# Two small loads on another queue, and half of the old rows of x loaded and split earlier

### What does this kernel compute?

```python
def conv_attn_mixer(h, w_in, ...):
    z = h @ w_in                       # h = rms_norm(x, g), 1024 features
    a_lin, a_gate, q, k, v = jnp.split(z, [...], axis=-1)
    a = a_lin * jax.nn.sigmoid(a_gate) # 512 channels
    a = causal_dwconv(a, conv_w, conv_b)
    ...
    o = chunked_rel_attention(q, k, v, qn_g, kn_g, rel_bias)
    return jnp.concatenate([a, o], axis=-1) @ w_out
```

### What was edited?

`params` and `live` are issued by ScalarE, ahead of its first work, and not by SyncE between pairs 1 and 2. SyncE issues the loads of old blocks 0 to 3 between pairs 4 and 5; blocks 4 to 7 stay behind pair 6. ScalarE splits old blocks 0 and 1 after the third of the four convolution gates, VectorE takes their low parts ahead of the fourth, `query_out(0)` goes ahead of `low(0)`, and `last_convs()` goes behind the last `old_low`.

```diff
             sp.dma_start(first[:, 1024:2048], wstream[0][:, 1024:2048]).then_inc(w_in[SLOT[0]], 16)
-            load(1)
-            sp.dma_start(par[:], params).then_inc(par_in, 16)
-            sp.dma_start(liveB[:], live.partition_broadcast(P)).then_inc(live_in, 16)
-            for n in range(2, T_K // 2 + 1):
+
+            def old_rows(i):
+                sp.dma_start(xr[:, 2 * i:2 * i + 2, :], xo[:, 2 * i:2 * i + 2, :]).then_inc(xold_in[i], 16)
+
+            for n in range(1, EARLY + 2):
                 load(n)
-            for i in range(4):
-                sp.dma_start(xr[:, 2 * i:2 * i + 2, :], xo[:, 2 * i:2 * i + 2, :]).then_inc(xold_in[i], 16)
+            old_rows(0)
+            old_rows(1)
+            for n in range(EARLY + 2, T_K // 2 + 1):
+                load(n)
+            old_rows(2)
+            old_rows(3)
             for n in range(T_K // 2 + 1, T_V // 2):
                 load(n)
...
+            act.dma_start(par[:], params).then_inc(par_in, 16)
+            act.dma_start(liveB[:], live.partition_broadcast(P)).then_inc(live_in, 16)
             act.preload_act_table_set(ROOTS)
...
             for m in range(CB):
                 sigmoid(m)
                 first_tap(m)
+                if m == 2:
+                    old_high(0)
+                    old_high(1)
             act.preload_act_table_set(ROOTS)
             split(0)
             split(1)
-            for m in range(KB):
+            for m in range(2, KB):
                 old_high(m)
...
             taps(8)
+            old_low(0)
+            old_low(1)
             glu_out(3)
             gated(3)
-            dve.wait_ge(glu, CB)
-            last_convs()
+            query_out(0)
             low(0)
             low(1)
-            query_out(0)
             query_out(1)
-            for m in range(KB):
+            for m in range(2, KB):
                 old_low(m)
                 if m in (2, 3):
                     query_out(m)
+            dve.wait_ge(glu, CB)
+            last_convs()
             taps(8)
             low(2)
```

### What does the profiler show before the change?

The page is one execution under the profiler, slowest core; times in us unless marked ns, Lnnn a source line. Parts: engine busy times, 40 slices in busy tenths (PEclk is TensorE's granted clock), DMA queues, the critical chain, the costliest instruction groups (busy, mean ns, idle before and its releaser), DMA issues.

```text
span 482.0 us, 9009 instructions; the slowest of 8 cores (478.5 to 482.0 us)
## 1 busy us (share of the span) xinstructions
PE 463.9 (96%) x3638; PEld 439.8 (91%) x3638; DVE 228.5 (47%) x676; ACT 164.1 (34%) x368; POOL 38.2 (8%) x79
## 2 busy tenths in 40 slices
PE   3899999999999999999999999999999999999997
PEld 3798997776798999999999999999999999999996
DVE  2459877777422422332233412445251565656553
ACT  4437643654242311111111331311232434434341
POOL 4000000000103930000000200000041000000000
PEclk9999999999999999999999999999999999999999
DMA  8899630412099999999999999999999799950001
GB/s 200 256 325 330 229 113 18 152 55 88 0 290 320 342 340 337 343 328 346 315 343 336 347 332 330 338 322 349 339 294 282 232 301 332 324 194 1 1 2 44
DMA packets 18330, 117.71 MB, mean 244 GB/s; under 512 B 2160, under 2 KB 2416, under 8 KB 5104
## 3 DMA queue, kind: packets, MB, share of 16 engines
q1 hardware_dynamic: 17568, 115.49, 72.7%
q10 hardware_dynamic: 720, 1.64, 1.1%
HBM read 116.59 MB, written 0.52 MB: 243 GB/s over the span
## 4 chain that ended last, share of the span: by engine, by line
PE 87%; DMA 4%; DVE 4%; ACT 3%; issue 1%; SPq 0%; DVEq 0%
PE ps L501 46%; PE ps L506 17%; PE ps L757 8%; PE ps L846 6%; DMA ring<-wstream 4%; PE ps L721 3%; DVE acc L1194 1%; PE ps L594 1%; PE ps L706 1%; PE ps L617 1%; PE ps L811 1%; PE ps L628 1%; DVE wl L1155 0%; DVE hn L1339 0%; ACT wh L909 0%
## 5 line engine op out<-in xcount | busy, mean ns | idle before, releaser
L501 PE MATMUL ps<-hn,ring 128*128 128x130 f32 (+2 forms) x1920 | 226.1, 275 | 1.5 <-issue 0.9
L501 PEld LDWEIGHTS ps<-hn,ring 128*128 128x128 f32 x1920 | 221.7, 191 | 4.0 <-issue 1.2
L1090 ACT ACTIVATE tC<-tG,par 128x132 f32<-128x132 f32 (+1 forms) x44 | 21.8, 496 | 120.5 <-DVE tG L1353 120.4
L1352 DVE TENSOR_TENSOR tG<-ps,rstdN 128x130 f32<-128x130 f32 (+1 forms) x44 | 12.9, 293 | 77.2 <-PE ps L501 77.1
L757 PE MATMUL ps<-hid,ring 128*128 128x130 f32 x352 | 42.8, 275 | 0.9 <-DVE hid L1383 0.9
L757 PEld LDWEIGHTS ps<-hid,ring 128*128 128x128 f32 x352 | 41.0, 191 | 1.1 <-issue 1.1
L1194 DVE SCALAR_TENSOR_TENSOR acc<-a,par,acc 128x132 f32<-128x132 f32 x120 | 33.7, 351 | 0.3 <-ACT acc L934 0.3
L501 PE MATMUL ps<-hf,ring 128*128 128x162 f32 (+1 forms) x128 | 20.7, 326 | 9.8 <-DMA ring<-wstream 9.8
L470 POOL TENSOR_TENSOR ssum<-ssum,sq 128x130 f32<-128x130 f32 (+1 forms) x21 | 13.3, 634 | 209.9 <-ACT sq L1073 209.0
L501 PEld LDWEIGHTS ps<-hf,ring 128*128 128x128 f32 x128 | 20.0, 216 | 10.1 <-DMA ring<-wstream 10.1
L846 PE MATMUL ps<-u,ring 128*128 128x130 f32 x256 | 28.8, 275 | 0.0
(11 more groups left out here) (197 smaller groups left out, 566.1 us busy)
## 6 DMA issues: line engine op xcount, KB each, us to landing
ring<-wstream SPq DMA_DIRECT2D x101, 1024.0 KB, 19.0
xr<-xo SPq DMA_DIRECT2D x4, 608.0 KB, 18.5
bm<-bias ACTq DMA_DIRECT2D x5, 320.0 KB, 2.9
ring<-wstream SPq DMA_DIRECT2D x2, 512.0 KB, 7.6
ringk<-wstream SPq DMA_DIRECT2D x1, 1024.0 KB, 19.5
ringv<-wstream SPq DMA_DIRECT2D x1, 1024.0 KB, 22.3
bm<-bias SPq DMA_DIRECT2D x3, 320.0 KB, 20.6
wspr<-wsp SPq DMA_DIRECT2D x1, 512.0 KB, 3.4
```

The source lines that it names most:

```text
L501: mm = pe.matmul(out, weights(n, half, k), src[:, k, c0:c1], start=k == 0, stop=k == KB - 1)
L1090: act.activation(tC[:, b % 2, 0:n + 2], tG[:, b % 2, 2:n + 4], ACT.Identity, scale=col(dw + 2), bias=col(dw + 3)).then_inc(g_tap2, 1)
```

### How long did it take before?

| | |
|---|---|
| time, median of 3 runs | 484.05 us (483.9 to 503.21) |
| the profiled execution: its time, and the span of its slowest core | 483.79 us, 482.0 us |
| spans of the eight cores | 478.5 to 482.0 us |
| TensorE matmul busy | 463.9 us, 96% of the span |
| VectorE, ScalarE, GpSimd busy | 228.5, 164.1, 38.2 us |
| TensorE idle before L501, put down to weights landing | 9.8 us in two waits, the longest 7.5 us |
| one load of two blocks of old rows (`xr<-xo`) | 608 KB, 18.5 us from issue to landing |
| `par<-params` | 189 KB, 12.0 us to landing |
| `liveB<-live`, broadcast to 128 partitions | 82 KB, 14.3 us to landing |

### Faster or slower?

About level: a run takes 0.42% more time than it did.

The change makes the kernel a little slower, far less than 2%: 1.0042 times the kernel before, 95% interval 1.0028 to 1.0056, which is 484.19 us against 486.2 us (484.19 x 1.0042). Timed once more beside two of the experiments the ratio was 1.0058, 1.0040 to 1.0077. The forecast was 484.3 us, 482.6 to 486.0 us.

What follows compares the result with a forecast made beforehand. The load queue, through the first key products' start, was taken to bound the kernel. 3.7 - 0.8 - (2.1 to 3.2) = +0.8 to -0.3, about +0.3 us on 484.05 us: 484.3 us, range 482.6 to 486.0 us.

Steps and rivals of the forecast that it cites:

- That the start of the first key products decides: Behind the first keys TensorE has hardly a gap, so their start, 39.57 us, counts; the load queue sets it.
- That 1.25 MB of old rows ahead of the key weights cost 3.7 us, less 0.8 us for the block split beforehand: Load queue: two 608 KB loads at 334 GB/s delay the key weights 3.7 us; the early low part saves 0.77 us.
- That the queue gets 2.1 to 3.2 us back when the small loads leave it: Load queue, 12 to 20 us: without parameters and broadcast mask, one or both traffic holes close, gaining 2.1 or 3.2 us.
- The hole: Load queue moving 159 and 246 GB/s from 12 to 20 us, against 334 GB/s later; closing both gains 3.2 us.
- That everything behind moves with TensorE, so that its own time stays as it was: Everything behind the first key products shifts with TensorE, so the sum, about +0.3 us, is the kernel's change.

### Why was the prediction wrong?

The forecast was 0.3 us for the change; measured were 2.0 us in the first timing and 2.8 us in the second. Two of its steps failed, a term of the sum that was mis-sized and a cost that was left out.

**That the start of the first key products decides: right, but not the whole of it.** In the traces of before and of the change, what follows the first 72 key products takes the same time on the slowest core: 482.0 - 39.57 - 12.75 = 429.7 us before, 485.7 - 40.57 - 15.54 = 429.6 us after. But the length of those 72 products was taken for fixed, and it isn't.

**That 1.25 MB of old rows ahead of the key weights cost 3.7 us, less 0.8 us for the block split beforehand: right within 0.4 us.** With only this part of the change, the slowest core's key weights were split from 38.15 us against 34.81 us, 3.3 us later (3.6 us in the mean of the eight cores), and the first key product came 2.5 us later. The way from the weights' landing to that product shortened from 4.76 to 3.9 us.

**That the queue gets 2.1 to 3.2 us back when the small loads leave it: mis-sized, and this is the first step that failed.** With only those loads moved the kernel was 0.8 us faster (ratio 0.9983, 0.9972 to 0.9993). The latest core's key weights were split 1.1 us earlier (33.7 against 34.8 us), but in the mean of the eight cores they were split 0.4 us later (33.2 against 32.8 us): the cores came closer together, and the queue as a whole got nothing back. The traffic from 12 to 20 us rose as forecast, to 329 to 345 GB/s on all cores. But the small rows then took time from the first rows of x and the first weights: from 4 to 12 us the cores moved 178 to 234 GB/s and no longer 242 to 271. The hole wasn't closed, it was moved to the front. TensorE's first product came at 8.2 to 10.0 us and not at 7.0 to 7.7 us. The Trainium skill, DMA: Bandwidth & Descriptors, section Issuing engines are not separate DMA queues, says that transfers issued by different engines interleave on the same 16 DMA engines; the fall of the traffic from 4 to 12 us agrees.

**That everything behind moves with TensorE, so that its own time stays as it was: wrong, and this is the second step that failed.** The prediction counted a later start and not what a longer wait does to the clock. In the trace of the kernel before, the wait ahead of the keys was at most 1.23 us and the granted clock stayed at 1.00. With the change it was 0.9 to 3.3 us; on five of the eight cores the granted clock then fell to 0.50, the 1.2 GHz level, and the next 72 products took 14.1 to 15.5 us instead of 12.7 us: 1.4 to 1.6 us more on four of them and 2.8 us on the slowest one. With TensorE kept at work through the wait by products of no use, the clock fell on no core, neither in the trace nor, by the cores' mean clock, in any of seven timed runs. That the wait brings the fall about is shown by this. What the fall costs rests on the traces, as the filling delayed the keys by 0.9 us itself: the ratio went from 1.0058 to 1.0040, and the two intervals overlap. The Trainium skill, TensorE: Matmul & The Clock Gate, Part 1, names two states of the array's clock gate, 1.2 GHz for idle and 2.4 GHz for busy; the granted clocks of 0.50 behind the wait and 1.00 otherwise agree.

**How much each made of the miss.** With the gain of the queue as measured on the latest core, the sum is 3.7 - 0.8 - 1.1 = +1.8 us for the first key product (traces: 41.1 against 39.6 us at the latest, 1.5 us), or 485.9 us, still in the range of 482.6 to 486.0 us. That leaves 0.2 us of the first timing and 1.0 us of the second for the falls of the clock; this share is a remainder and was not measured by itself. It is less than the 2.8 us of the traced core for two reasons: not every core meets both, and the kernel before has falls of its own. The cores' mean clock tells of one in 29 of its 39 timed runs of the two later timings, and those took 484.2 us against 483.0 us for the others. The trace that the prediction was read from shows none.

**The main cause of the measured outcome** is the second of the two loads of old rows put ahead of the key weights, 608 KB for blocks 2 and 3, of which nothing is split before the key weights. The prediction had its cost in the sum and expected the small loads to pay for it, which they did not. With this one load put back behind them, and everything else of the change kept, the ratio was 0.9990 (0.9980 to 1.0001) against 1.0058 (1.0040 to 1.0077) with it: 3.3 us. It acts in two ways. The key weights are split later, from 37.2 and not 35.4 us at the latest and 1.6 us later in the mean of the cores; and behind the longer wait the clock falls, on five cores of the trace with this load and on none without it, which costs 1.4 to 2.8 us on such a core. How the 3.3 us divide between the two is not shown. The rest of the change, the first load, the small loads and the moved work, together leave the time where it was.

### What carries over to other kernels?

Count every byte that is put ahead of the load that sets the next stage's start. Here each 608 KB put that load off by some 1.7 us (two of them 3.3 us on the latest core), and splitting the first block beforehand gave back only 0.86 us, so bytes used early did not pay for their place in the queue either. When a change makes TensorE wait longer in one place, look at the granted clock behind the wait as well: a wait of 3 us took up to 2.8 us more from the products behind it. Before a hole in the traffic is booked as a gain of a second queue, ask which transfers the moved packets will run beside. And compare the mean clock of the cores over all timed runs with that of the one trace: the trace of before showed no fall, most runs of the same kernel had one.

### What did the hardware show that was not expected?

**The clock falls on some cores and not on others behind the same wait.** Take four traces, thirty-two cores: the whole change, the same with one load put back, only the old rows moved, and only the small loads moved but issued later. No clock fell at the keys behind a wait of 1.93 us or less. Of twelve waits of 2.2 to 3.4 us, ten were followed by a fall and two, of 2.88 and 3.04 us, were not. In the first trace of the change a fall stood behind a wait of 1.88 us and another behind 2.81 us, and none behind 2.10, 2.35 and 2.86 us. What decides it is not shown. It isn't bound to the keys: with only the old rows moved, core 4 waited 2.64 us for weights up to 21.75 us, its clock stood at 0.50 from 22 to 24 us, and the next 32 products took 6.35 us; on the slowest core of before the same 32 took 4.68 us behind a wait of 2.35 us. Its key weights came late all the same (37.4 us), so that fall is not seen in its keys.

**Of two neighbouring cores only one has the hole.** In the kernel before, cores 1, 3, 5 and 7 move 203 to 226 GB/s from 12 to 20 us, and cores 0, 2, 4 and 6 move 333 to 342. The windows of core 2 and then of core 3:

```profile
4.00:12.00 8.00, 4.96 (x20) 4.96 (x21) 3.51 (x12) 4.04 (x14) 3.58 (x7) 1.00 0.92 260
12.00:20.00 8.00, 7.09 (x52) 6.84 (x51) 2.00 (x7) 3.50 (x9) 0.00 (x0) 1.00 1.02 337
```

```profile
4.00:12.00 8.00, 4.54 (x17) 4.54 (x18) 3.42 (x12) 3.94 (x14) 3.58 (x7) 1.00 0.97 242
12.00:20.00 8.00, 7.82 (x51) 7.58 (x50) 2.10 (x8) 3.47 (x10) 0.00 (x0) 1.00 0.74 203
```

With only the old rows moved it is cores 0, 3, 4 and 7 (202 to 215 GB/s), with the small loads on ScalarE's queue behind its first four squares cores 1, 2, 4 and 6 (211 to 217): each time exactly one of 0 and 1, of 2 and 3, of 4 and 5, of 6 and 7. The Trainium skill, HBM Reference, section Specifications (TRN2), says that two cores share one memory stack's bandwidth, so cores that share no data can still meet there; that the traffic of the two is uneven in this stretch is what the traces add, and its cause stays open. With both small loads at the front no core of the three traces of the second timing (the change, the same with one load put back, the same with the wait filled) and of the one with only these loads moved is below 316 GB/s from 12 to 20 us, and most cores lose traffic from 4 to 12 us instead. With nothing else moved, that evens the cores out: the first key product comes at 37.3 to 38.5 us and no longer at 36.1 to 39.6 us. As the time is that of the slowest core, this is a gain even though the faster cores lose up to 1.9 us.
